# A two-layer DeltaNet and pooling backbone on eight cores: norms delivered tile by tile, two feed-forward pairs interleaved, ScalarE's tables named by hand

## The edit

ScalarE's tables are loaded by hand, from two sets: one that has both Ln and Exp, and one that has SiLU; a helper remembers which is loaded and loads the other where a function needs it, at the place of the call. In a wide norm the reciprocal root's row is masked at its edges first; then each channel tile is scaled by its factor and the row in one operation, and the shift times the token mask is added in a second, after which that tile is signalled. In a feed-forward block the first two pairs run with the channel tile outermost, over four PSUM banks. Between the windows of the pooling stand the two tiles of the norm that each needs.

```diff
@@ -356,6 +356,14 @@
         a_used = sem("a_used")
         g_pe, g_act, g_dve, gc_stored = sem("g_pe"), sem("g_act"), sem("g_dve"), sem("gc_stored")
 
+        LNEXP, SILU = "natural_log_exp_and_others", "silu_and_others"
+        table = [None]
+
+        def want(act, name):
+            if table[0] != name:
+                act.preload_act_table_set(name)
+                table[0] = name
+
         block = es.enter_context(nc.Block())
...
@@ -409,12 +417,15 @@
         def gates_act(act, v, i):
             if (v, i) == (2, 0):
                 act.wait_ge(g_dve, G_LOG)
+                want(act, LNEXP)
                 act.activation(ga[0][:, :], ga[0][:, :], ACT.Exp).then_inc(g_act, 1)
             if (v, i) == (3, 2):
                 act.wait_ge(g_pe, 3)
                 act.activation(gcrow[0:NU * HEADS, :], ps[0:NU * HEADS, 7 * HALF + 2 * NU * HEADS:7 * HALF + 2 * NU * HEADS + P], ACT.Copy).then_inc(g_act, 1)
                 act.activation(cols["gc"][:, :], cols["gc"][:, :], ACT.Copy, scale=-1.0)
+                want(act, LNEXP)
                 act.activation(cols["kdec"][:, :], cols["kdec"][:, :], ACT.Exp)
+                want(act, LNEXP)
                 act.activation(cols["etot"][:, :], cols["etot"][:, :], ACT.Exp)
...
@@ -539,10 +552,12 @@
             if kind(v - LAG) == "k":
                 u = kidx(v - LAG)
                 act.wait_ge(l_read, 3 * u + 3)
+                want(act, LNEXP)
                 act.activation(rs[:, :], rs[:, :], ACT.Exp, scale=-0.5).then_inc(l_rs, 1)
             if kind(v - 1) in ("k", "v"):
                 act.wait_ge(p_conv, v - 1)
                 a = abuf(v - 1)
+                want(act, SILU)
                 act.activation(a[:, :], a[:, :], ACT.Silu).then_inc(p_silu, 1)
                 if kind(v - 1) == "k":
...
@@ -1091,35 +1116,58 @@
                 mm = pe.matmul(bank(7, WN), ones, wide_v[:, k, :], start=k == 0, stop=k == KT - 1)
             mm.then_inc(m_sum, 1)
 
-        def wnorm_dve(dve, i, chain):
+        def wnorm_row(dve, i, chain):
+            dve.wait_ge(m_rs, i + 1)
+            for o in (0, WN - BEFORE):
+                ins = dve.tensor_tensor(rrow[:, o:o + BEFORE], rrow[:, o:o + BEFORE], sc(C_VALID + o, BEFORE), ALU.mult)
+            chain(ins)
+
+        def wnorm_dve(dve, i, ks, chain):
             sh = {0: (0, 3), 1: (1, 0), 2: (1, 3)}[i]
-            dve.wait_ge(m_rs, i + 1)
-            chain(dve.tensor_tensor(wide_v, h_v, rrow[:, 0:WN].rearrange("p (x t) -> p x t", x=1).to_broadcast([P, KT, WN]), ALU.mult))
-            for k in range(KT):
-                ins = dve.tensor_scalar(wide_v[:, k, :], wide_v[:, k, :], sc(C_A + KT * (2 + i) + k), ml(*sh, k), ALU.mult, ALU.add)
-            chain(ins)
-            for o in (0, WN - BEFORE):
-                ins = dve.tensor_tensor(wide_v[:, :, o:o + BEFORE], wide_v[:, :, o:o + BEFORE],
-                                        sc(C_VALID + o, BEFORE).rearrange("p (x t) -> p x t", x=1).to_broadcast([P, KT, BEFORE]), ALU.mult)
-            ins.then_inc(m_done, 1)
+            first = chain.n
+
+            def scaled(k):
+                dve.scalar_tensor_tensor(wide_v[:, k, :], h_v[:, k, :], sc(C_A + KT * (2 + i) + k), rrow[:, 0:WN], ALU.mult, ALU.mult).then_inc(chain.sem, 1)
+                chain.n += 1
+
+            scaled(ks[0])
+            for k in ks:
+                if k != ks[-1]:
+                    scaled(k + 1)
+                dve.wait_ge(chain.sem, first + k - ks[0] + 1)
+                dve.scalar_tensor_tensor(wide_v[:, k, :], sc(C_VALID, WN), ml(*sh, k), wide_v[:, k, :], ALU.mult, ALU.add).then_inc(m_done, 1)
 
 
         FC = {0: (0, WN, 0, WN), 1: (OUT0, GN1, OUT0 + 1, OWN)}
 
         def ffn_pe(pe, L):
             go, gn, uo, un = FC[L]
-            pe.wait_ge(m_done, 1 if L == 0 else 3)
-            for j in range(FT):
+            gate = lambda j, k: pe.matmul(bank(2 * (j % 2), gn), wgu[(P_GU[L] + j) % NGU][:, k * P:(k + 1) * P], wide_v[:, k, go:go + gn], start=k == 0, stop=k == KT - 1)
+            up = lambda j, k: pe.matmul(bank(2 * (j % 2) + 1, un), wgu[(P_GU[L] + j) % NGU][:, UNIT + k * P:UNIT + (k + 1) * P], wide_v[:, k, uo:uo + un],
+                                        start=k == 0, stop=k == KT - 1)
+            for j in range(2):
                 pair_ready(pe, P_GU[L] + j)
-                w = wgu[(P_GU[L] + j) % NGU]
+            need(pe, f_pad, FT * L)
+            need(pe, f_hid, FT * L)
+            for k in range(KT):
+                pe.wait_ge(m_done, KT * 2 * L + k + 1)
+                for j in range(2):
+                    mm = gate(j, k)
+                    if k == KT - 1:
+                        mm.then_inc(f_gate, 1)
+                    mm = up(j, k)
+                    if k == KT - 1:
+                        mm.then_inc(gu_used, 1)
+            for j in range(2, FT):
+                pair_ready(pe, P_GU[L] + j)
                 J = FT * L + j
                 need(pe, f_pad, J - 1)
                 for k in range(KT):
-                    mm = pe.matmul(bank(2 * (j % 2), gn), w[:, k * P:(k + 1) * P], wide_v[:, k, go:go + gn], start=k == 0, stop=k == KT - 1)
+                    mm = gate(j, k)
                 mm.then_inc(f_gate, 1)
                 need(pe, f_hid, J - 1)
                 for k in range(KT):
-                    mm = pe.matmul(bank(2 * (j % 2) + 1, un), w[:, UNIT + k * P:UNIT + (k + 1) * P], wide_v[:, k, uo:uo + un], start=k == 0, stop=k == KT - 1)
+                    mm = up(j, k)
...
@@ -1519,12 +1576,14 @@
                 dve.wait_ge(o_made2, m + 1)
                 dve.scalar_tensor_tensor(h_v[:, m, :], bank(4 + m % 2, WN), ml(0, 2, m), x_v[:, m, :], ALU.mult, ALU.add).then_inc(h_added, 1)
             fchain = pchain = nchain = Chain(dve, f_self)
-            wnorm_dve(dve, 0, nchain)
+            wnorm_row(dve, 0, nchain)
+            wnorm_dve(dve, 0, range(KT), nchain)
             ffn_dve(dve, 0, fchain)
-            wnorm_dve(dve, 1, nchain)
-            dve.wait_ge(m_done, 2)
+            wnorm_row(dve, 1, nchain)
             for i, win in enumerate(POOL_WINDOWS):
                 pair = lambda t: t.rearrange("p (k t) -> p k t", k=2)
+                wnorm_dve(dve, 1, range(2 * i, 2 * i + 2), nchain)
+                dve.wait_ge(m_done, KT + 2 * i + 2)
                 wide2 = wide_v[:, 2 * i:2 * i + 2, :]
                 src, lo, hi, reach, n = wide2, 0, WN, 1, 0
                 while 2 ** n < win:
@@ -1543,7 +1602,8 @@
                 dve.wait_ge(pl_made, m + 1)
                 h = h_v[:, m, OUT0:OUT0 + GN1]
                 dve.scalar_tensor_tensor(h, bank(m % 7, GN1), sc(C_PG + m), h, ALU.mult, ALU.add).then_inc(h_added, 1)
-            wnorm_dve(dve, 2, nchain)
+            wnorm_row(dve, 2, nchain)
+            wnorm_dve(dve, 2, range(KT), nchain)
             ffn_dve(dve, 1, fchain)
 
         @block.tensor
```

## The computation

```python
def rms_norm(x, w):
    xf = x.astype(jnp.float32)
    y = xf * lax.rsqrt(jnp.mean(xf * xf, axis=-1, keepdims=True) + EPS)
    return (y * w.astype(jnp.float32)).astype(x.dtype)
...
def deltanet_mixer(h_lat, h_ctx, w_in, conv_w, a_log, dt_bias, norm_w, w_out, ctx_out):
    def project(h):
        p = h @ w_in
        qkv = jax.nn.silu(dw_conv(p[..., :3 * DN_DIM], conv_w))
...
        q, k, v = l2norm(heads[0]), l2norm(heads[1]), heads[2]
        beta = jax.nn.sigmoid(gates[:2])
        g = -jnp.exp(a_log.astype(jnp.float32))[:, None, :, None] * jax.nn.softplus(
            gates[2:] + dt_bias.astype(jnp.float32)[:, None, :, None])
        return q, k, v, z, beta, g
...
def pool_mixer(h, w_grp, scale):
    # four channel groups of 256: centred mean over 2, 4, 8, 16 tokens minus the token, a linear map per group
...
        d = (mean - hf[..., sl]).astype(h.dtype)
        outs.append(d @ w_grp[gi])
    return jnp.concatenate(outs, axis=-1) * scale
...
def conv_ffn(h, w_gate, w_up, conv_w, conv_b, w_down):      # 1024 -> 2816 -> 1024, three taps over the tokens
    g = dw_conv(h @ w_gate, conv_w) + conv_b
    return (jax.nn.silu(g) * (h @ w_up)) @ w_down
...
    for i in range(DEPTH):      # layer 0: DeltaNet, layer 1: pooling
...
        sh1, sc1, gt1, sh2, sc2, gt2 = [m[:, None, :] for m in _ada(c, ada_w[i], ada_b[i])]
        hin = rms_norm(h, norm_mix_w[i]) * (1.0 + sc1) + sh1
...
        h = h + gt1 * y
        h = h + gt2 * conv_ffn(rms_norm(h, norm_ffn_w[i]) * (1.0 + sc2) + sh2,
                               ffn_w_gate[i], ffn_w_up[i], ffn_conv[i], ffn_conv_b[i], ffn_w_down[i])
```

## The kernel as it stood

| what | before |
|---|---|
| time, median of 3 (lowest) | 1174.32 us (1172.88) |
| profiled execution, its own time; span of its slowest core | 1170.55 us; 1168.7 us |
| spans of the 8 cores | 1154.6 to 1168.7 us |
| busy: TensorE, VectorE, ScalarE, GpSimd | 945.6, 705.5, 422.2, 223.9 us |
| 120 to 250 us (projections): TensorE, VectorE, ScalarE busy | 128.24, 120.37, 87.70 of 130 us |
| 250 to 440 us (decay matrices): the same | 148.31, 123.21, 104.13 of 190 us |
| 840 to 882 us (readout, output, norm): the same | 26.96, 12.03, 12.87 of 42 us, clock 0.84 |
| 1005 to 1045 us (end of block 0, norm, pooling, norm) | 23.79, 19.35, 9.68 of 40 us, clock 0.84 |
| 882 to 1005, 1045 to 1169 us (feed-forward 0 and 1): TensorE busy | 122.48 of 123, 120.08 of 124 us |
| TensorE idle ahead of the first gate, which starts at 882.00 us | 6.23 us |
| a gate of 8 calls in the chain of waits, feed-forward 0: first, later ones | 3.85, 2.01 us |
| table loads of ScalarE, 1.28 us each: SiLU and Ln of the projections, their Exp, decay Exp | 15 and 9, 8, 6 |
| table loads of the three wide norms: Ln, Exp | 3, 3 |

### Profiler output for the unedited kernel

The page is one execution under the profiler, slowest core; times in us unless marked ns, Lnnn a source line. Parts: engine busy times, 40 slices in busy tenths (PEclk is TensorE's granted clock), DMA queues, the critical chain, the costliest instruction groups (busy, mean ns, idle before and its releaser), DMA issues.

```text
span 1168.7 us, 16016 instructions; the slowest of 8 cores (1154.6 to 1168.7 us)
## 1 busy us (share of the span) xinstructions
PE 945.6 (81%) x6278; PEld 870.4 (74%) x6278; DVE 705.5 (60%) x1257; ACT 422.2 (36%) x728; POOL 223.9 (19%) x156
## 2 busy tenths in 40 slices
PE   1936999999678667847886778887978999859998
PEld 0214888888567666837886778887878999859998
DVE  4776899999355497995779787566523331063320
ACT  1257267877365442224242333422222110121110
POOL 0250102212134444004232223234100000000000
PEclk9966999999888878978998888989988999979999
DMA  9902647875577776986644445759299864938824
GB/s 292 310 0 73 198 141 234 260 211 185 172 204 214 210 166 206 280 239 178 162 129 135 124 118 143 243 152 290 69 325 336 257 212 148 338 127 289 299 98 145
DMA packets 143986, 231.15 MB, mean 198 GB/s; under 512 B 51567, under 2 KB 99815, under 8 KB 141863
## 3 DMA queue, kind: packets, MB, share of 16 engines
q1 hardware_dynamic: 141607, 221.74, 61.5%
q10 hardware_dynamic: 2304, 8.39, 2.4%
HBM read 204.70 MB, written 25.39 MB: 197 GB/s over the span
## 4 chain that ended last, share of the span: by engine, by line
PE 49%; DVE 17%; DMA 11%; issue 11%; SPq 4%; ACT 4%; POOL 3%; POOLq 0%; DVEq 0%; ACTq 0%
PE ps L489 10%; PE ps L1118 7%; PE ps L1131 7%; PE ps L1122 7%; DMA xs<-xT 2%; PE ps L912 2%; DMA nt_scratch<-nt 2%; PE ps L941 2%; PE ps L926 2%; PE ps L1592 2%; DMA astc<-ada_t_in 2%; PE ps L919 2%; PE ps L499 2%; DMA astg<-ada_t_in 2%; PE ps L898 1%
## 5 line engine op out<-in xcount | busy, mean ns | idle before, releaser
L489 PE MATMUL ps<-pxh,wh 128*128 128x446 f32 (+1 forms) x408 | 160.0, 392 | 30.3 <-DVE pxl L1454 30.3
L489 PE MATMUL ps<-pxl,wh 128*128 128x446 f32 (+1 forms) x408 | 151.0, 370 | 0.0
L489 PE MATMUL ps<-pxh,wl 128*128 128x446 f32 (+1 forms) x408 | 150.8, 370 | 0.0
L571 DVE SCALAR_TENSOR_TENSOR acc<-pad,small,acc 128x1332 f32<-128x1332 f32 x64 | 124.3, 1943 | 1.5
L489 PEld LDWEIGHTS ps<-pxh,wh 128*128 128x128 f32 x408 | 78.5, 192 | 43.0 <-issue 22.8
L1118 PE MATMUL ps<-wide,wgu 128*128 128x148 f32 (+1 forms) x704 | 94.4, 289 | 12.7 <-DVE wide L1102 12.7
L1118 PEld LDWEIGHTS ps<-wide,wgu 128*128 128x128 f32 x704 | 90.0, 197 | 13.1 <-DVE wide L1102 13.1
L373 POOL TENSOR_TENSOR wl<-wraw,wh 128x1024 fp32r<-128x1024 f32 x17 | 50.6, 2976 | 230.4 <-ACT wh L369 220.4
L1122 PE MATMUL ps<-wide,wgu 128*128 128x148 f32 (+1 forms) x704 | 91.2, 283 | 0.0
L1122 PEld LDWEIGHTS ps<-wide,wgu 128*128 128x128 f32 x704 | 87.3, 192 | 0.0
L1131 PE MATMUL ps<-hid,wdn 128*128 128x148 f32 (+1 forms) x704 | 84.1, 282 | 1.0 <-issue 1.0
(11 more groups left out here) (262 smaller groups left out, 1793.8 us busy)
## 6 DMA issues: line engine op xcount, KB each, us to landing
wgu<-w_units_in SPq DMA_DIRECT2D x49, 1024.0 KB, 6.6
astg<-ada_t_in SPq DMA_DIRECT2D x53, 512.0 KB, 5.7
wdn<-w_down_in SPq DMA_DIRECT2D x16, 1408.0 KB, 12.4
k<-k_scratch SPq DMA_DIRECT2D x30, 512.0 KB, 6.4
astc<-ada_t_in SPq DMA_DIRECT2D x27, 512.0 KB, 8.1
wraw<-w_units_in SPq DMA_DIRECT2D x17, 512.0 KB, 8.0
wqb<-w_units_in ACTq DMA_DIRECT2D x16, 512.0 KB, 11.6
decay<-gc_scratch SPq DMA_DIRECT2D x15, 512.0 KB, 7.7
```

Source lines behind the costliest of these rows:

```text
L489: mm = pe.matmul(out, wt[v % 2][:, k * P:(k + 1) * P], x, start=k == 0 and n == 0, stop=k == KT - 1 and n == 2)
L571: ins = dve.scalar_tensor_tensor(a[:, :], p_[:, j:j + CV], conv_tap(kv, h, j), a[:, :], ALU.mult, ALU.add)
```

## On the chip

The kernel now needs 0.68% more time.

| | before | after |
|---|---|---|
| median of 11 runs (lowest) | 1174.32 us (1169.32) | 1181.1 us (1177.15) |
| ratio, with 95% interval | | 1.0068 (1.004 to 1.0097) |
| profiled execution: its time; slowest core; mean of the 8 spans | 1170.55; 1168.7; 1163.1 us | 1179.73; 1177.9; 1169.9 us |

The kernel became slower by 0.68%, some 8 us. In some executions the cores of a die ran at a lower granted clock and took longer; the medians count every execution, the ratios leave those out.

What follows compares the result with a forecast made beforehand. The prediction took the tail from 873 us, where TensorE idles at each norm, as the bound. Tail 8.6 + front 1.3 - 2 for exposed loads gave 8 us, plus 1 for the clock: 1165 us, range 1157 to 1172.

Steps and rivals of the forecast that it cites:

- 8 from the stages: Whole kernel: tail 8.6 us and front 1.3 us gained, less about 2 us for exposed decay loads, 8 us in all.
- 1 from the clock: Clock allowance: 1 us added to the sum; at the first norm, a shorter gap might give up to 1.9 us.
- The terms for the first norm: Norm ahead of a hidden layer: 1.3 us table load plus 2.7 us earlier start, less 0.9 us wait, net 3.1 us.
- forecast 2.7 less: First norm: first tile ready some 1.4 us after the exponential, where TensorE started 4.14 us after it; gives 2.7 us.
- forecast 0.9: Hidden layer: tile 0 finishes only after two taps-and-SiLU rounds, so the third pair's up waits about 0.9 us.
- The strongest rival named in the forecast: Interleaving two pairs over four banks stalls TensorE; part of the 1179 us case, no separate chance given.
- about 2 us in all: Front: of six or seven decay-exponential loads written behind the GpSimd wait, some come onto the path, costing about 2 us.
- its case for the other side: All seven exposed loads count (9 us), pooling's extra 2 us isn't covered, four banks stall TensorE: 1179 us; no separate chance.
- the load ahead of the first reciprocal root: Front of the kernel: this table load goes, gaining 1.3 us.
- Pooling's norm: Norm before pooling: loads off the path gain about 2.3 us, VectorE's work grows from 4.0 to 6.1 us; net 0.2 us.
- the third norm: Third norm in the tail: 2.2 us of loads plus 2.7 - 0.9 of the rest, 4.0 us gained.
- Readout: Readout in the tail: one table load goes, gaining 1.3 us.

## Review

### Why the prediction was wrong

The forecast was 1165 us (1157 to 1172), 9 us less than before: 8 from the stages and 1 from the clock. Measured were 1181.1 us, ratio 1.0068 (1.004 to 1.0097), 8 us more. "Within 2%" was right.

**Main cause: a wait for weights that the sum did not have.** The forecast had TensorE start the first feed-forward block as soon as the first norm tile stood, 2.7 us earlier and 1.3 us of table load on top. The interleaved start needs the second gate and up pair before its first product, and that transfer stands in SyncE's queue behind four down tiles, 5.6 MB that nobody reads for another 90 us. TensorE waited 8.3 to 14.0 us for weights on every core (none before), and from output projection to down product the mean core took 125.9 us for 120.3. With that one transfer moved ahead of the down tiles it took 118.8 us, and the kernel's ratio to before fell from 1.0068 to 0.9992. The failed step is the one that read the path of the norm from the chain of waits of before and took the weights as there. In that chain they cost nothing, but with little to spare: on core 6 the transfer landed 26.6 us after its issue and was first used after 27.9 us, and on the eight cores it landed 1.2 to 5.4 us ahead of its use. The change wanted it 18 us after its issue, 9.9 us sooner (5.7 since the second pair is now needed together with the first, 2.9 for the first norm tile, 1.3 for the table load), and it took 28.0 us. Undoing the interleaving alone left 0 to 4.0 us of wait per core, so both the earlier norm and the interleaving used up that time. The time that a transfer has to spare is not in a chain that it doesn't end.

The terms for the first norm themselves held. From its last square to the end of the exponential it took 2.4 us for 3.7 (forecast 1.3 less). With the transfer and the table load both moved, the first gate started 1.4 us after the exponential on every core, for 4.2 before (forecast 2.7 less). First gate to down product took 1.0 us more in the changed kernel (forecast 0.9). The strongest rival named in the forecast, four banks that stall TensorE, did not come: from the first gate to the third pair's gate the mean core took 10.3 us, before 10.4.

**Second cause: exposed table loads, seen but priced at a third.** The forecast said that the loads ahead of the decay exponentials had run inside a wait for GpSimd and, written by hand behind it, would come onto the path, about 2 us in all. Six of them came; the readout started 5.8 us later on the mean core (843.6 for 837.8). With the load put back ahead of the wait it started at 837.5 us and the ratio fell to 1.0012. So 5.8 of 6 x 1.28 = 7.7 us counted, as much as the wait for weights costs in the stage times (5.6 us), and the failed step is the price: it took the loads as mostly covered by other work, where the chain of the kernel before had the decay exponentials in it four times between 318 and 465 us (core 1). The forecast had the full price only in its case for the other side (9 us, 1179 us in all), which is close to what came, though by luck, as that case had no wait for weights.

Each load took 1283 ns in the traces, which is the figure of the Trainium skill, page "ScalarE: Activation LUTs", section "What ACT_TABLE_LOAD costs". The drain of about 1380 ns that this section of the Trainium skill adds for every switch does not show in them: an instruction that waits for nothing else starts 0.02 us after the load. The section "Table sets: the hidden batching unit" of the same page of the Trainium skill says that Ln and Exp share a set; the trace agrees, since no load stands between the two after the change, in any of the norms.

**Gain ahead of the projections: none seen.** The forecast took 1.3 us from the load ahead of the first reciprocal root. The load is gone, but no stage behind it starts earlier: the projections' first SiLU came at 157.5 us on the mean core, for 156.6, and with the decay loads back ahead of their wait the readout started only 0.3 us earlier than in the kernel before. The cores are spread over 154 to 161 us at that SiLU, so 1.3 us could hide there; what took the gain stays open.

**Norms in the tail: two thirds of what was forecast.** From the first down product to the end 2.9 us were gained for 4.2. In both norms the load ahead of Ln, counted at 0.9 to 1.0 us, had been nearly hidden behind the sum over the channels: in the kernel before it ended 0.05 us after the sum in the norm before pooling and 0.3 us after it in the third. Pooling's norm still came out as forecast (0.1 us gained for 0.2), because the added work of VectorE cost less too: from the exponential to the last window's difference 14.0 us for 12.8, forecast 2.1 more, since each operation of 0.37 us starts before the one ahead has ended and two take 0.66 us. But the third norm got nothing from two loads less. Its chain on core 6, before and then after:

```profile
1032.77 2.15 ACT wide L1082 x8
1034.92 0.02 issue
1034.94 1.28 ACT L1084
1036.22 0.01 issue
1036.23 0.38 ACT rrow L1084
1036.62 0.02 issue
1036.63 0.04 ACT L1086
1036.67 1.26 issue
1037.93 0.34 ACT rrow L1086
```

```profile
1045.78 1.90 ACT wide L1104 x7
1047.68 3.23 PE ps L1116 x16
...
1050.93 0.39 ACT rrow L1107
...
1051.35 0.34 ACT rrow L1110
...
1053.07 0.77 PE ps L1145 x2
```

From the first square to the end of the exponential it takes 5.5 us before and 5.9 after (5.5 and 5.85 on the mean core). The loads (L1084, L1086) left the chain and the sum (L1116) came into it, at 3.23 us for 2.25: pooling is spread out more, and TensorE's granted clock was 0.50 from 1045 to 1047.6 us and 0.70 over the sum (1047.6 to 1051 us), against 1.00 before (1033 to 1036 us). That the clock lengthened the sum is read from these rows; no run tests it alone.

What holds of the forecast is behind the third norm: the gate starts 1.4 us after the exponential for 4.2. The forecast's 1 us for the clock came in the second feed-forward block and not in the first: from first gate to third pair's gate the mean core took 8.2 us there for 9.8. On core 0, and two others like it, the granted clock over the first gate was 1.00 after an idle time of 2.2 us, for 0.50 after 6.5 us before; on core 6, one of the other five, it was 0.57 over the first 4 us. From that first gate to the end the mean core gained 0.4 us in all: 1.6 by the clock, less 1.2 at the third pair, 0.8 of them where its up waits for the hidden tile (core 6; forecast 0.9).

**Readout: better than forecast.** 1.7 us were gained for 1.3: a part of the load ahead of Ln went with that ahead of Exp. On cores whose three sums took 2.23 us the readout took 6.5 us for 8.6; where they took 3.6 us, 7.9 for 9.3.

**The whole.** With both causes taken out the kernel has ratio 0.9953 (0.9934 to 0.9972), 5.5 us less than before. Gains that the forecast counted stay away even so: the 1.3 us ahead of the projections, the 2.2 us of loads in the third norm, and, in the first feed-forward block, what is left of the wait for weights (0.3 to 4.8 us per core).

### What to carry to other kernels

Before a stage is made to start earlier, or to hold more operands at its start, read for each of them when it lands and what stands ahead of it in its queue; a chain of waits shows none of the spare time that the change is about to use up (here 1.2 to 5.4 us, where the change wanted the weights 9.9 us sooner). A table load placed by hand belongs ahead of the wait of the function that needs it, not ahead of the function. A wait for several sources that loses one of them gains only down to the next: here a load of 1.28 us lay beside a sum that ended 1.0 to 1.6 us after its last square.

### What the runs showed of the hardware

- A switch of ScalarE's table cost 1.28 us and some 0.02 us to the instruction on either side: on core 1 before, the load of 322.32 us follows an activation of 321.01 us that is given 1.29 us in the chain, and the SiLU starts at 323.62. In both traces every load took 1283 ns, and wherever the next activation waited for nothing else it started within 0.02 us.
- One SyncE queue served its transfers in the order of issue: from 830 us on, no transfer landed ahead of one issued before it, on any core, before or after. With four transfers of 1408 KB ahead, 1 MB took 27.97 us to land while the core moved 355 GB/s (866 to 891 us); moving the transfer up took 8.5 us from output projection to first gate. The page "DMA: Bandwidth & Descriptors" of the Trainium skill (section "Queues, rings and completion order") says that each engine consumes its ring's descriptors in order; the run agrees.
- A wait for weights costs more than its length: behind a wait of 5.46 us a gate took 4.31 us, where one takes 2.01 at full clock (core 7 with the second pair moved ahead of the down tiles; granted clock 0.50 from 891.2 to 895.4 us).
- After pooling, TensorE's work on few products between waits left the clock down: the sum of the third norm took 3.23 us at a granted clock of 0.70, where it had taken 2.25 at 1.00, so that a TensorE step off the path came onto it.
